# Where a group's first section is routed: the fourth attention stage, through one PSUM bank

### Which function is being tuned?

```python
def hybrid_layer(x, w_in, ...):
    (sb_q, sb_k, sb_v, nsa_q, ck, cv, sk, sv, wk, wv, nsa_g, mb_q, mb_k, mb_v, merge_g) = jnp.split(x @ w_in, split_points, axis=-1)
    ...
    g = jax.nn.sigmoid(merge_g).reshape(B, S, N_BRANCHES, D)
    mix = g[:, :, 0] * (o_sb @ w_br_sb) + g[:, :, 1] * (o_nsa @ w_br_nsa) + g[:, :, 2] * (o_moba @ w_br_moba)
    x = layer_norm(DEEPNORM_ALPHA * x + mix @ w_out, ln1_g, ln1_b)
    return layer_norm(DEEPNORM_ALPHA * x + peer_ffn(x, peer_wq, peer_k1, peer_k2, peer_u, peer_v), ln2_g, ln2_b)

def peer_ffn(x, w_q, sub_k1, sub_k2, u_tab, v_tab):
    ...
        q = jnp.einsum('td,dhc->thc', xb, w_q)
        s1 = jnp.einsum('thc,hkc->thk', q[..., :half], sub_k1).astype(jnp.float32)
        s2 = jnp.einsum('thc,hkc->thk', q[..., half:], sub_k2).astype(jnp.float32)
        ...
        idx = jnp.take_along_axis(cidx, pos, axis=-1)
        g = jax.nn.softmax(top, axis=-1)
        act = jax.nn.gelu(jnp.einsum('thkd,td->thk', u_tab[idx], xb).astype(jnp.float32))
        return jnp.einsum('thk,thkd->td', (g * act).astype(v_tab.dtype), v_tab[idx])
```

### What was edited?

Stage four now holds the first section's whole chain: tanh, merge, output, turn, norm, query, match and routing. Stage five holds all twelve gates of the second section. The chain's pieces go through bank 6 alone, one at a time, where turn, query and match had banks 0 and 1 in turn. The weight ring's order follows. The routing's comparison buffer for the first section moves from `row_buf` into `G`, where gate 12 is to be written, so that gate's copy waits for both tiles' routing.

```diff
--- before.py
+++ after.py
@@ -190,12 +190,11 @@
 def early_section():
 
 
-    first = [("tanh", 0, b, 0.0) for b in (2, 1, 0)] + [("gate", 0, (HALF_GATES, part), 0.0) for part in range(PARTS)]
-    first += gate_steps(HALF_GATES + 1) + [("merge", 0, k, 1.5) for k in range(12)] + section_outs(0) + gate_steps(HALF_GATES + 2)
-    second = [("norm", 0, 1, 0.0)] + gate_steps(HALF_GATES + 3)
-    second += [("turn", 0, k, 1.5) for k in range(2 * ST)] + sum([query_steps(0, k) for k in range(4)], [])
-    second += [("match", 0, k, 1.2) for k in range(2 * ST)] + [("route", 0, tt, 0.5) for tt in range(ST)]
-    return first, second + sum([gate_steps(p) for p in range(HALF_GATES + 4, GATES)], [])
+    chain = [("tanh", 0, b, 0.0) for b in (2, 1, 0)] + [("merge", 0, k, 1.5) for k in range(12)] + section_outs(0)
+    turn = [("turn", 0, k, 1.5) for k in range(2 * ST)]
+    chain += turn[0:2] + [("norm", 0, 1, 0.0)] + turn[2:4] + sum([query_steps(0, k) for k in range(4)], [])
+    chain += [("match", 0, k, 1.2) for k in range(2 * ST)] + [("route", 0, tt, 0.5) for tt in range(ST)]
+    return chain, sum([gate_steps(p) for p in range(HALF_GATES, GATES)], [])
 
 
 def head_steps(g):
@@ -284,12 +283,12 @@
         if g < NG:
             out += [("v", g, h) for h in range(2)] + [("a0", g, h) for h in range(2)] + [("gate", g, n) for n in GATES_FIRST]
             out += [("br", 2 * g, b) for b in (2, 1, 0)] + [("o", 2 * g, n) for n in range(8)]
-            out += [("gate", g, n) for n in GATES_NEXT] + [("q", 2 * g, n) for n in range(8)] + [("k", 2 * g)]
+            out += [("q", 2 * g, n) for n in range(8)] + [("k", 2 * g)]
             out += [("gate", g, n) for n in GATES_LAST]
     return out
 
 
-GATES_FIRST, GATES_NEXT, GATES_LAST = range(0, 28), range(28, 32), range(32, 2 * GATES)
+GATES_FIRST, GATES_LAST = range(0, GATES), range(GATES, 2 * GATES)
 RING_ORDER = ring_order()
 RING_AT = {item: n for n, item in enumerate(RING_ORDER)}
 HEAD_KINDS = ("hturn", "proj", "vals", "squeeze")
@@ -539,7 +538,6 @@
         cv_sh = scratch[:, 1, SEQ:2 * SEQ]
         c_kept = KA[0:2 * HD, 1, 0:GW]
         q_sb = oT[:, 0, :]
-        eqbuf = row_buf[:, :]
         pc_T = row_buf
         zcn = cand
 
@@ -623,17 +621,15 @@
         def piece(sec, kind, k):
 
 
-            if SECTIONS[sec][1] > 0:
-                return bank(6 + k % 2)
-            return bank(6 if kind in ("merge", "out") else k % 2)
+            return bank(6 + k % 2 if SECTIONS[sec][1] > 0 else 6)
 
         def depth(sec, kind):
 
-            return 1 if SECTIONS[sec][1] == 0 and kind in ("merge", "out") else 2
+            return 1 if SECTIONS[sec][1] == 0 else 2
 
         def gate_bank(p):
 
-            return bank(1 if p > HALF_GATES + 3 and p % 2 == 1 else 6)
+            return bank(1 if p > HALF_GATES and p % 2 == 1 else 6)
 
         early, later = scratch[:, 0, 0:ITEM], scratch[:, 0, ITEM:2 * ITEM]
         last = scratch[:, 1, 2 * SEQ:4096]
@@ -811,8 +807,6 @@
                 norm_rows(sec)
                 for n in range(4, 8):
                     load("o", sec, n)
-                for n in GATES_NEXT:
-                    load("gate", g, n)
                 for n in range(8):
                     load("q", sec, n)
                 load("k", sec)
@@ -889,7 +883,7 @@
                     hf, b = a % 4 // 2, 2 - a // 4
                     if a == 0:
                         pe.wait_ge(oT_copied, GT * g + ST * (s_ + 1))
-                        pe.wait_ge(gate_copied, GATES * g + (HALF_GATES + 2 if s_ == 0 else GATES))
+                        pe.wait_ge(gate_copied, GATES * g + (HALF_GATES if s_ == 0 else GATES))
                     if a >= deep:
                         pe.wait_ge(merged, 12 * sec + a - deep + 1)
                     w = (arrived if a % 4 == 0 else held)("br", sec, b)
@@ -922,9 +916,7 @@
                     t = ST * s_ + a // 2
                     if a % 2 == 0:
                         pe.wait_ge(ln1_done, GT * g + t + 1)
-                    if a == 0 and s_ == 0:
-                        pe.wait_ge(rows_read, ROW_READ[("shift", GT * g + GT - 1, 0)])
-                    if a == 1 and s_ > 0:
+                    if a == (0 if s_ == 0 else 1):
                         pe.wait_ge(out_added, 2 * ST * (sec + 1))
                     if a >= deep:
                         pe.wait_ge(x1T_copied, 2 * ST * sec + a - deep + 1)
@@ -1062,12 +1054,12 @@
                         if part == 0:
                             if p == 0:
                                 pe.wait_ge(scores_copied, 2 * GT * g)
-                            elif p == HALF_GATES + 2:
-                                pe.wait_ge(out_added, 2 * ST * (NS * g + 1))
-                            elif p == HALF_GATES + 5:
+                            elif p == HALF_GATES:
                                 pe.wait_ge(scores_copied, 2 * ST * (NS * g + 1))
+                            elif p == HALF_GATES + 1:
+                                pe.wait_ge(rows_read, ROW_READ[("shift", GT * g + GT - 1, 0)])
                             else:
-                                pe.wait_ge(gate_copied, k - (p > HALF_GATES + 4))
+                                pe.wait_ge(gate_copied, k - (p > HALF_GATES + 1))
                         w = (arrived if p % 2 == 0 else held)("gate", g, PARTS * (p // 2) + part)
                         for c in range(2):
                             for n in range(2):
@@ -1386,7 +1378,7 @@
                         if part == PARTS - 1:
                             act.wait_ge(gate_done, GATES * g + p + 1)
                             if p == HALF_GATES:
-                                act.wait_ge(idx_ready, GT * g)
+                                act.wait_ge(idx_ready, GT * g + ST)
                             b, kc = p % HALF_GATES // 4, 2 * (p % 4)
                             nc.scalar.copy(G[:, b, p // HALF_GATES, SW * kc:SW * (kc + 2)], gate_bank(p)).then_inc(gate_copied, 1)
                     elif kind == "zc":
@@ -1626,7 +1618,11 @@
                 g = T // GT
                 sl = GT * (g % 2) + t
                 dve.wait_ge(scores_copied, 2 * (T + 1))
-                dve.wait_ge(values_done, pairs_before(GT * g + GT - 1) + 1)
+                if t < ST:
+                    eqbuf = G[:, 0, 1, 0:512]
+                else:
+                    eqbuf = row_buf[:, :]
+                    dve.wait_ge(values_done, pairs_before(GT * g + GT - 1) + 1)
                 for h in range(PH):
                     for b in range(2):
                         j = 2 * h + b
```

### Where does the old version spend its time?

One profiled execution on the slowest core, in us unless ns is written; L12 is line 12 of the kernel. 1 busy time (PEld: TensorE's weight loads), 2 busy tenths in 40 slices (PEclk: granted clock), 3 DMA queues, 4 the chain that ended last, 5 costly groups with the idle time before them and its releaser, 6 DMA issues.

```text
span 2808.1 us, 30205 instructions
## 1 busy us (share of the span) xinstructions
PE 2448.5 (87%) x10636; PEld 1478.8 (53%) x10636; DVE 1943.9 (69%) x4008; ACT 786.4 (28%) x1564; POOL 1234.4 (44%) x1028
## 2 busy tenths in 40 slices
PE   8998998999998989988999997999989999987036
PEld 4665476575545457646654465475445456653012
DVE  0123244677987887575886887588888888688875
ACT  2243222213344332311343222213344332201001
POOL 0000022344554453342653655364555354656875
PEclk9998999997989999998998998999989999999668
DMA  3323258786887787965897999787878687998998
GB/s 144 105 68 105 91 211 341 274 279 219 281 286 286 274 315 262 390 268 175 321 337 270 340 357 373 304 286 278 278 268 305 242 298 281 390 373 327 353 380 303
DMA packets 223607, 774.88 MB, mean 276 GB/s; under 512 B 23136, under 2 KB 39648, under 8 KB 218976
## 3 DMA queue, kind: packets, MB, share of 16 engines
q0 software_dynamic: 147456, 536.94, 52.5%
q1 hardware_dynamic: 73120, 225.70, 22.3%
q10 hardware_dynamic: 2880, 10.31, 0.9%
HBM read 764.47 MB, written 8.39 MB: 275 GB/s over the span
## 4 chain that ended last, share of the span: by engine, by line
PE 57%; DVE 16%; DMA 9%; issue 8%; POOL 7%; ACT 3%; another core or an unknown queue 1%; DVEq 0%; ACTq 0%; POOLq 0%; SPq 0%
PE ps L1075 16%; PE ps L915 7%; PE ps L1003 6%; DVE x L1555 6%; PE ps L1108 6%; PE ps L946 5%; DMA rows<-in_table_v,idx 4%; POOL rows L852 4%; PE ps L898 3%; PE ps L1143 3%; PE ps L1012 2%; DMA wring<-in_merge 2%; DVE rows L1540 2%; PE ps L1208 1%; PE ps L1169 1%
## 5 line engine op out<-in xcount | busy, mean ns | idle before, releaser
L852 POOL DMA_INDIRECT rows<-in_table_u,idx x460 | 555.4, 1207 | 996.1 <-DVE idx L1663 453.5
L1075 PE MATMUL ps<-xT,wring 128*128 128x256 f32 x3072 | 766.0, 399 | 47.9 <-ACT G L1391 20.8
L852 POOL DMA_INDIRECT rows<-in_table_v,idx x434 | 531.8, 1225 | 506.1 <-DVE x L1555 366.6
L1075 PEld LDWEIGHTS ps<-xT,wring 128*128 128x128 f32 x3072 | 585.0, 197 | 231.3 <-issue 85.1
L1540 DVE CUSTOM_DVE_ANT_0 rows<-rows,x 128x1024 f32<-128x1024 f32 x460 | 552.1, 1224 | 95.2 <-DMA rows<-in_table_u,idx 86.9
L1555 DVE SCALAR_TENSOR_TENSOR x<-rows,wts,x 128x1024 f32<-128x1024 f32 x414 | 531.4, 1284 | 86.2 <-DMA rows<-in_table_v,idx 55.4
L1108 PE MATMUL ps<-KA,QA 33*128 33x512 f32 (+7 forms) x576 | 255.7, 545 | 28.6 <-DVE negm L1799 17.4
L1409 ACT ACTIVATE scratch<-scratch,negm 128x640 f32<-128x640 f32 (+7 forms) x192 | 143.5, 747 | 442.7 <-DVE negm L1799 417.7
L1799 DVE CUSTOM_DVE_ANT_0 scratch<-ps,cst 128x128 f32<-128x128 f32 (+3 forms) x192 | 87.0, 455 | 139.6 <-PE ps L1108 136.7
L915 PE MATMUL ps<-wring,G 128*128 128x512 f32 x384 | 180.7, 609 | 1.7 <-DVE x L1715 1.7
L1108 PEld LDWEIGHTS ps<-KA,QA 33*128 33x128 f32 (+1 forms) x576 | 88.7, 197 | 143.4 <-issue 93.8
(11 more groups left out here) (209 smaller groups left out, 2967.4 us busy)
## 6 DMA issues: line engine op xcount, KB each, us to landing
wring<-in_merge SPq DMA_DIRECT2D x216, 512.0 KB
wring<-in_w_out_h SPq DMA_DIRECT2D x48, 512.0 KB
wring<-in_w_query SPq DMA_DIRECT2D x32, 512.0 KB
G<-in_w_query SPq DMA_DIRECT2D x12, 1024.0 KB, 14.4
G<-in_x SPq DMA_DIRECT2D x16, 512.0 KB, 8.3
G<-in_ln SPq DMA_DIRECT2D x8, 1024.0 KB, 7.6
rows<-in_table_u,idx POOLq DMA_INDIRECT x460
rows<-in_table_v,idx POOLq DMA_INDIRECT x434
```

Source lines behind the costliest of these rows:

```text
L852: pool.indirect_dma_start(row_slot(n), None, tab_u if table == "u" else tab_v, bass.IndirectOffsetOnAxis(ap=idx[:, GT * (g % 2) + t, e:e + ...
L1075: mm = pe.matmul(gate_bank(p)[:, SW * n:SW * (n + 1)], w[:, lo:lo + P], xT[:, kc, SW * (p // HALF_GATES):SW * (p // HALF_GATES + 1)], star ...
```

### How long did it take before?

| what | value |
|---|---|
| median of three runs (lowest, highest) | 2768.85 us (2768.7, 2770.24) |
| the profiled execution: span from first to last instruction | 2808.1 us |
| TensorE matmul busy | 2448.5 us, 87% |
| VectorE busy | 1943.9 us, 69% |
| GpSimd busy | 1234.4 us, 44% |
| ScalarE busy | 786.4 us, 28% |
| mean granted TensorE clock | 0.933 of full speed |
| HBM read | 764.47 MB, 275 GB/s over the span |

### What was predicted before the run?

TensorE was taken to set the pace up to the last routing, gathers of expert rows after it. Earlier routing 21 us plus lighter loads 8 less handovers 4 gave 25 us gain: 2744 us, range 2714 to 2776.

### What happened to the run time?

Change in run time: +1.8%.

The changed kernel took 2821.89 us (median of four runs, 2811.63 to 2835.73) against 2769.55 us before: 1.0177 times as long, with a 95% interval of 1.0137 to 1.0217. It is some 50 us slower (52 by the medians, 49 by the ratio), where 25 us of gain were forecast.

A forecast was written before the change was run, and what follows sets the result against it.

The forecast's parts named there:

- the gates ahead of the routing: Before the first section's routing: taking gates 12 to 15 away brings routing at least 32 us earlier in every group.
- The handovers: Twelve turn, query and match pieces a group wait in one bank for ScalarE copies: 2 us a group, about 4 counted.
- The forecast's bad case: Nothing hides twelve handovers, 48 us over four groups, and VectorE's merges are held up: about 2785 us; slower had 0.17.
- The copy of gate 12: ScalarE's copy waits for both routings; other streams stand between, within the cost of 2 us a group, about 4 counted.
- The tail: Expert-row gathers after the last routing: 14 rows fetched earlier, at 1.55 us each, take 21 us off.
- The fifth stage's burst of loads: Query weights loaded in stage four save 15 of TensorE's 40 us lost in four windows; half reaches the end, 8 us.

### Why was the prediction wrong?

It forecast 2744 us and a gain; the kernel took 2821.89 us, 1.0177 times the time before. The range, 2714 to 2776 us, did not hold it.

**The main cause.** With gates 12 to 15 taken out, the chain from tanh to routing leaves TensorE without work in stage four. Its idle time there rose from 44 to 116 us over the four groups, its granted clock fell from 0.89-0.95 to 0.83-0.87, and its busy time over stages four and five rose by 48.5 us for the same matmuls: the two stages took 107 us longer. TensorE now waits 31.8 us over the four groups for a copy that stands behind ScalarE's tanh, where it waited nothing, and 25.6 us instead of 8.5 for VectorE's norms and output rows. With all four gates put back where they had stood, and the chain left in stage four in its one bank, the kernel took 2791.41 us: some 30 us of the loss of 50 belong to the gates' place. The remaining 1.0073 times, 20 us by the ratio and 24 against the median of 2767.67 us that the kernel before took beside it, are what is left for the chain's new place and bank; the single bank alone, in the old place, cost about 10 us (1.0033 times).

**The step that failed: the gates ahead of the routing were counted as delay only.** The prediction said that four gates of 8.0 us out of the way bring the routing forward by 32 us in every group, and priced nothing for what they had covered. They were TensorE's filler while ScalarE did the tanh and VectorE the norms and output rows: without them the waits for these alone took 49 us more over the four groups, and the matmuls of stages four and five 48.5 us more at the lower clock. The routing came only 19 to 25 us earlier after the start of stage four, and in the last group 11 us later on the clock of the whole run. Moving two of the four gates behind the routing and one norm behind two turns in the kernel before, with the end of the chain left in stage five and in two banks, gave 2782.21 us, 1.0044 times the time: there too the routing came earlier, and it was no gain.

**The handovers were priced at 2 us a group.** The sum carried half of that, 4 us in all, for twelve pieces a group that go through one bank and wait for ScalarE's copies. The bank by itself, with the chain in its old place, cost about 10 us, and TensorE's waits for these copies rose from 12.2 to 21.3 us over the four groups. In the changed kernel they are 28.5 us, 4 us a group more than before: the term was too small, but it is not the main error. The forecast's bad case, 48 us from twelve handovers of 1 us and VectorE's merges held up by earlier expert rows, had the size of the loss but not its cause: the handovers did not cost that, and TensorE's waits for merges in stage four hardly changed (23.2 and 24.4 us).

**The copy of gate 12.** The prediction let this wait for both routings disappear among other streams. That holds: ScalarE stood 40.5 us there, and freeing it left the time at 2820.43 us.

**The tail.** The expert work left after the last routing was to be shorter by 21 us, from 14 more rows fetched ahead of it. The direction was right and the size too small: the build placed 865 of 1024 expert steps ahead of it instead of 838, and the tail fell from 253.9 to 217.6 us, 36 us. It was 27 steps though the routing came less early than forecast, so the reckoning of 14 rows from 32 us did not hold, and that it erred on the safe side was luck; the shares are set by the model at build time. What the shorter tail is worth in the time was not separated. With the first section's expert steps held back to about their old place (844 ahead of the tail) the changed kernel took 2870.02 us, 48 us more, but the tail was only 17 us longer; 29 us came up in stage five, where TensorE's waits for VectorE's stick-breaking rows rose from 9.8 to 40.5 us.

**The fifth stage's burst of loads.** 15 us of TensorE's idle time were to go, and its idle time in stage five fell from 43 to 30 us. The number was met by luck, the mechanism for the most part missed. TensorE's waits for weights in stage five fell only from 17.0 to 12.4 us; what went besides are the 12.2 us of waits for the chain's copies, which moved into stage four and grew there, while waits for the gates' own copies and for VectorE's rows came up by 11 us. The 40 us from which the 15 were taken were misread too: the four windows run past the end of stage five, and 24 of the 40 us lie behind it, 18.1 of them three waits for VectorE's merges in the third group's following head (from 1725.9 to 1760 us).

So the tail's gain was there, and what the gates had covered, put at nothing in the sum, outweighed it.

**What stays open.** Putting gates 12 and 13 back took only 7 us off, within the measurement's uncertainty, although it removed the four waits of 8.0 us. Putting gates 14 and 15 back as well took 22 us more, but between those two traces stages four and five gain only 8 us and the tail loses 15, and 28 us are gained in the heads and early stages, for which no run gives a reason. Which of the small waits matters most was not separated, nor how the last 20 to 24 us divide between the company of stage four's score rows and the bank.

### What carries over to other kernels?

Before moving work out of a dependent chain to shorten it, ask which engine ran that work and what the others did meanwhile: independent matmuls between a chain's steps may be its cover and not its delay. An earlier start of a later stage is worth only what remains after the gaps it opens, and here TensorE's gaps were paid twice: 59 us of idle time and 48.5 us of longer matmuls at the lower clock, in stages four and five. A long wait in the list can be worth nothing (40.5 us of ScalarE's here): only a run without it tells. And a term that comes out near its number is not yet right: see which waits went.

### What did the runs show of the hardware?

The clock cost about as much as the gaps. In stages four and five TensorE's idle time grew by 59 us and its busy time by 48.5 us, with the count of matmuls unchanged; half-speed time rose from about 86 to about 213 us, by the granted clock of these stages in the four groups, which is enough for the longer busy time. The Trainium skill, page "TensorE: Matmul & The Clock Gate", section "A second HAM failure mode: psum-queue depth-cycling", describes a bf16 kernel whose TensorE idles for moments between groups of matmuls as it cycles through PSUM banks, with the clock swinging between its two levels. The changed kernel's stage four, in fp32 and with its chain in one bank, agrees as to the short idle times and the swinging clock (0.83 to 0.87 on average). One bank alone did not bring it about: with the chain left in stage five the clock there stood at 0.95 to 1.00.

A table load of ScalarE took 1.28 us (around the three tanh of the changed kernel's first group, at 216.40 and 223.22 us); it began within 0.02 us of the end of the instruction ahead, and the next one followed within 0.02 us. The Trainium skill, page "ScalarE: Activation LUTs", section "What ACT_TABLE_LOAD costs", has about 1283 ns for the load, with which the trace agrees, and a drain of about 1380 ns beside it, of which this trace shows nothing.
